# The row shuffles ahead of a state-space stage, moved from the sync engine's DMA queue to ScalarE's

## The chip, the cores and the metric

The kernel runs on one core of a Trainium2 chip. TensorE (PE), VectorE (DVE), ScalarE (ACT), GpSimd (POOL) and SyncE (SP) each run their own instruction stream and meet only at semaphores; SP computes nothing, it waits and issues DMA transfers. ACT and POOL can issue transfers too. All transfers run on the core's 16 DMA engines. In the profile the transfers that SP issues stand under queue q1, those of ACT under q10, those of POOL under q0. The metric is the device time of one execution in microseconds (us).

## The reference, cut to what matters

Two layers run over 512 prompt tokens and 64 sample tokens (8 sequences of 8), 1024 channels wide. Layer 0 mixes tokens by windowed attention, layer 1 by a diagonal complex state-space scan; each is followed by a mixture of 32 experts. Around each stands an RMS norm and a residual sum:

```
for layer in range(2):
    np_ = rmsnorm(xp, norm_mix[layer])
    mp  = attention(np_) if layer == 0 else s5_mix(np_)      # s5: u -> B u -> scan -> C h + D u -> gelu -> GLU
    xp  = xp + mp
    xp  = xp + hier_moe(rmsnorm(xp, norm_ffn[layer]))        # top 2 of 32 experts
y = rmsnorm(xp, norm_final)
```

The change lies between the expert stage of layer 0 and the state-space mixer of layer 1: at `rmsnorm(xp, norm_mix[1])`.

## The kernel before

The 576 tokens stand as five tiles (`NT`): tiles 0 to 3 hold 128 prompt tokens each, tile 4 the 64 sample tokens. `X` is the residual, `XN` (a part of the tile that the profile calls XNT) the normed rows, one token in one partition of SBUF.

**From experts to scan.** At the end of the expert stage of layer 0 (`moe(0, 4)` on every engine) these things happen.

- SP reads the experts' rows back from DRAM, five transfers in the order of `tiles(2)`, which is 4, 0, 1, 2, 3 (`rows_back`, line 514; PH or XNT from y_scratch). Behind them it issues the first two of eight blocks of state-space constants (`block_in(0)`, `block_in(1)`, by `ring_load`, line 399; 1472 KB each, 128 rows of 11776 bytes, from block_scratch).
- For each tile DVE adds the two experts' rows into `X` (line 1515), ACT squares the sum and takes the root (`norm_act`, lines 747 and 750), and DVE takes the reciprocal and writes the normed rows (`norm_dve`, lines 770 and 773), which raises the semaphore `xn_done`. DVE norms a tile only after it has updated the next one, and the last tile at once.
- The scan works on chunks of 8 tokens, so the normed rows are shuffled from one token a partition to one chunk a partition: `AL` has 72 partitions of 8 rows of 4 KB and lies in the tile that the profile calls RING. Before the change SP does this, lines 535 to 538: it waits for `xn_done` of a tile and issues one transfer RING<-XNT (512 KB, for tile 4 256 KB). A prompt tile lands on 16 partitions, every fourth of the first 64; tile 4 on the 8 partitions 64 to 71. Behind the five shuffles SP issues `block_in(2)` and `block_in(3)`, lines 539 and 540.
- The stage ends at a barrier of the four computing engines (`end_phase`, line 322; SP is not in it).

**The scan.** For each of eight blocks k, POOL gathers a part of `AL` (`u_gather`, line 727, after one wait for all five shuffles, `al_in` at line 731), PE transposes it (L1953), makes the kernel's taps (L1981) and chunk sums (L1965), ACT evacuates them (L1030, L1035, L1055), DVE adds D to the taps (L1548) and scans, SP lays the taps out as a Toeplitz matrix in eight transfers (L547, PH<-PH, 64 KB each), and PE forms the outputs (L1995, L1999). The first loads of constants are used by PE at L1943. PE fills some idle time with matmuls whose result is unused (`keep_busy`, line 1594). Blocks 4 to 7 are issued by ACT (L1023), while SP issues the Toeplitz transfers.

Two more sites of the trace serve for comparison: ACT stores normed rows to DRAM (`xt_and_store`, line 803) while SP loads expert weights, and ACT stores key and value rows while SP loads weights of the attention's output.

Of the kernel before, what the change touches and what calls it, by code (L numbers as in the profile page):

```python
# [21 lines left out]
NT = 5  # L22
ROWS = [P, P, P, P, NSEQ * DSEQ]
# [25 lines left out]
NCH = NTOK // L  # L49
PCH = SEQ // L  # L50
# [20 lines left out]
def build(nc, x_prompt, x_sample, cache_k, cache_v, st_re, st_im, norm_mix, norm_ffn, norm_final,  # L71
# [4 lines left out]
    with ctx:  # L76
        def sem(name):
            return ctx.enter_context(nc.semaphore(name))
# [7 lines left out]
        XN = XNT[:, 0:NT * D].rearrange("p (t d) -> p t d", t=NT)  # L86
# [35 lines left out]
        def bank(i, n=1):  # L122
            return PSUM[:, i:i + n, :]
# [149 lines left out]
        AL = RF[0:NCH, 0:L * D].rearrange("p (s d) -> p s d", s=L)  # L273
# [40 lines left out]
        def S(name):  # L314
            if name not in s:
                s[name] = sem(name)
            return s[name]
# [4 lines left out]
        def end_phase(eng, n):  # L322

            eng.drain().then_inc(phase, 1)
            eng.wait_ge(phase, NENG * n)
# [51 lines left out]
        def tiles(n):  # L377
            return TILES.get(n, range(NT))

        def place(n, t):  # L380

            return NT * n + list(tiles(n)).index(t)
# [5 lines left out]
        def _(sp):  # L388
# [132 lines left out]
            def block_in(k):  # L521
                ring_load(Q_SSM + k, [(slot(SLOT[Q_SSM + k])[:, 0:BLK_F], blk_d[k])])
# [9 lines left out]
            rows_back(0)  # L532
            for k in (0, 1):
                block_in(k)
            for t in tiles(2):
                sp.wait_ge(S("xn_done"), place(2, t) + 1)
                rows = AL[t:PCH:4, :, :] if t < 4 else AL[PCH:NCH, :, :]
                sp.dma_start(rows, XN[0:ROWS[t], t, :]).then_inc(S("al_in"), 16)
            for k in (2, 3):
                block_in(k)  # L540

# [199 lines left out]
        def norm_act(act, n, t):  # L741
            if n == 0:
                act.wait_ge(S(f"x_in{t}"), 16)
            else:
                act.wait_ge(S("x_updated"), place(n, t) - NT + 1)
            r = ROWS[t]
            nc.scalar.activation(XN[0:r, t, :], X[0:r, t, :], ACT.Square,  # L747
                                 accum_out=SS[0:r, n, t:t + 1]).then_inc(S("squares"), 1)
            act.wait_ge(S("squares"), place(n, t) + 1)
            nc.scalar.activation(RSTD[0:r, n, t:t + 1], SS[0:r, n, t:t + 1], ACT.Sqrt, bias=EPSC[0:r, :],  # L750
                                 scale=1.0 / D).then_inc(S("roots"), 1)
# [54 lines left out]
        def gamma_load(act, n):  # L806
            src = [norm_mix[0:1, :], norm_ffn[0:1, :], norm_mix[1:2, :], norm_ffn[1:2, :],
                   norm_final.rearrange("(o d) -> o d", o=1)][n]
            if n:
                act.wait_ge(S("xn_done"), NT * n)  # L810
            act.dma_start(GAM[:, :], src.to_broadcast([P, D])).then_inc(S("gamma_in"), 16)
# [17 lines left out]
        def _(act):  # L829
# [127 lines left out]
            def moe(layer, ph):  # L957
                gamma_load(act, 2 + 2 * layer)
                act.wait_ge(S("shifted"), 2 * layer + 1)
                nc.scalar.activation(GE, GE, ACT.Exp).then_inc(S("exps"), 1)  # L960
                act.wait_ge(S("shifted"), 2 * layer + 2)
                nc.scalar.activation(EX, EX, ACT.Exp).then_inc(S("exps"), 1)
                act.wait_ge(S("routed"), layer + 1)

                n0 = PAIRS * layer

                def tokens_out(i):
                    act.wait_ge(S("xg_transposed"), n0 + i + 1)
                    if i >= 2:
                        act.wait_ge(S("gate_up"), n0 + i - 1)  # L970
                    nc.scalar.activation(XGT[:, i % 2, :, :], bank(0, 2).rearrange("p b (c t) -> p (b c) t", c=4),  # L971
                                         ACT.Copy).then_inc(S("xgt_ready"), 1)

                def gates(i):
                    act.wait_ge(S("gate_up"), n0 + i + 1)
                    nc.scalar.activation(SG[:, i % 2, :], PSUM[:, 2 + i % 2, 0:FF], ACT.Silu).then_inc(S("silu_ready"), 1)  # L976

                def expert_rows(i):
                    b = i % 2
                    act.wait_ge(S("expert_out"), n0 + i + 1)  # L980
                    if i >= 2:
                        act.wait_ge(S(f"y_stored{b}"), 16 * (ROUNDS * layer + i // 2))
                    nc.scalar.activation(YB[:, b, 512:1024], PSUM[:, 4 + 2 * b + 1, :], ACT.Copy).then_inc(S("yb_act"), 1)

                tokens_out(0)
                for i in range(PAIRS):
                    gates(i)
                    if i + 1 < PAIRS:
                        tokens_out(i + 1)
                    if i:  # L990
                        expert_rows(i - 1)
                expert_rows(PAIRS - 1)
                act.wait_ge(S("overflow_known"), layer + 1)
                n = act.value_load(OVR[0:1, layer, 0:1], min_val=0, max_val=OVP)
                before = act.value_load(OVR[0:1, 0, 0:1], min_val=0, max_val=OVP) if layer else 0
                for b in range(2):
                    act.wait_ge(S(f"y_stored{b}"), 16 * ROUNDS * (layer + 1))
                with act.If(n > 0):
                    with act.Fori(0, OVP) as j:
                        with act.If(j < n):  # L1000
                            act.wait_ge(S("ov_pe"), (before + j) * 4 + 1)
                            nc.scalar.activation(XGT[:, 0, :, :], bank(0, 2).rearrange("p b (c t) -> p (b c) t", c=4),
                                                 ACT.Copy).then_inc(S("ov_act"), 1)
                            act.wait_ge(S("ov_pe"), (before + j) * 4 + 2)
                            nc.scalar.activation(SG[:, 0, :], PSUM[:, 2, 0:FF], ACT.Silu).then_inc(S("ov_act"), 1)
                            act.wait_ge(S("ov_pe"), (before + j) * 4 + 4)
                            nc.scalar.activation(YB[:, 0, :], bank(4, 2).rearrange("p b n -> p (b n)"), ACT.Copy
                                                 ).then_inc(S("ov_act"), 1)
                if layer == 0:
                    act.wait_ge(S("st_transposed"), 1)  # L1010
                    nc.scalar.activation(HS.rearrange("p r g s -> p r s g"),
                                         PSUM[:, 0:2, 0:NSEQ * GP].rearrange("p r (s g) -> p r s g", s=NSEQ), ACT.Copy
                                         ).then_inc(S("hs_in"), 1)
                for t in tiles(2 + 2 * layer):
                    norm_act(act, 2 + 2 * layer, t)
                end_phase(act, ph)

            moe(0, 4)

            def block_in(k):  # L1020
# [71 lines left out]
            act.wait_ge(S("h_out"), 16 * 6)  # L1092
            end_phase(act, 5)
            moe(1, 6)


# [1005 lines left out]
```

## Time and profile before

| what | us |
|---|---|
| median of 3 runs | 937.62 |
| lowest and highest run | 926.84 and 938.92 |
| span of the profiled execution, first to last instruction | 923.8 |
| stage from the rows' read-back (475.9) to the first gather for the scan (512.5) | 36.6 |

The span leaves out what lies around the instructions, so a run's time is larger than the span of its profile: the three times stand 3.0 to 15.1 us above it, the median 13.8 us. Positions in the span are given in us from its start. A row of the timeline reads: start, duration, engine, line, operation, written tile <- read tiles, shape, count and in brackets how long the engine had been idle and what ended that. "SPq" and "ACTq" are DMA issues. In the table by windows the granted clock of TensorE is given as a share of full speed (0.50 is 1.2 GHz, 1.00 is 2.4 GHz), then the mean busy share of the 16 DMA engines and what they moved.

### The profile page before, as it was taken

The page shows a single profiled execution, that of the slowest core. Times are in us where ns is not written, and L with a number is a line of the kernel's source. Part 1 is how long each engine was busy: PE and PEld are TensorE (multiplying, and loading weights), DVE is VectorE, ACT ScalarE, POOL GpSimd, SP SyncE. Part 2 cuts the span into 40 slices and gives each one's busy share as a digit, 9 for nine tenths or more (in the row PEclk, how much of TensorE's full clock was granted, in tenths as well). Part 3 has the DMA queues.
Part 4 walks back from the last instruction along what each step waited for, and adds up shares of the span by engine and source line. Part 5 has one row for each costly group of instructions (what it writes and reads, how often), then busy time and mean ns, then how long its engine had stood idle before and what let it go on. Part 6 is the DMA issues. An engine that isn't in the chain of part 4 may idle for free.

```text
span 923.8 us, 12813 instructions
## 1 busy us (share of the span) xinstructions
PE 768.5 (83%) x4895; PEld 481.0 (52%) x4895; DVE 405.7 (44%) x1001; ACT 259.9 (28%) x554; POOL 151.3 (16%) x233
## 2 busy tenths in 40 slices
PE   3899977999899898999733689799999888999730
PEld 2344445868545695555423567544345487555410
DVE  3378695867588370111128677301112162211118
ACT  6020034635111202322213355310014311322113
POOL 1020003000779001332110201000000001333110
PEclk9999996979999889999976899899999979999885
DMA  9462135000532898999869787780131296999946
GB/s 341 145 201 101 51 112 221 2 0 2 200 117 114 290 411 303 409 411 402 351 201 309 198 209 174 212 313 0 49 133 46 70 396 245 405 409 408 396 156 226
DMA packets 75381, 201.81 MB, mean 218 GB/s; under 512 B 14872, under 2 KB 29592, under 8 KB 74264
## 3 DMA queue, kind: packets, MB, share of 16 engines
q1 hardware_dynamic: 58360, 161.77, 48.7%
q0 software_dynamic: 9696, 19.75, 6.1%
q10 hardware_dynamic: 7264, 19.46, 5.8%
q8 instruction: 40, 0.66, 0.3%
q14 instruction: 21, 0.17, 0.1%
HBM read 171.64 MB, written 39.39 MB: 228 GB/s over the span
## 4 chain that ended last, share of the span: by engine, by line
PE 63%; DMA 11%; DVE 11%; ACT 6%; SPq 5%; issue 3%; POOL 0%; PEldq 0%; DVEq 0%; POOLq 0%; PEld 0%; ACTq 0%
PE PSUM L2049 14%; PE PSUM L1852 10%; PE PSUM L1637 8%; PE PSUM L1796 7%; PE PSUM L1873 5%; DMA RING<-in_moe_w_up 3%; PE PSUM L1840 3%; DMA RING<-in_attn_w_qkv 3%; DVE X L1515 2%; SPq L476 2%; PE PSUM L1727 2%; PE PSUM L1999 2%; PE PSUM L1995 2%; DVE XNT L773 2%; PE PSUM L1594 2%
## 5 line engine op out<-in xcount | busy, mean ns | idle before, releaser
L1637 PE MATMUL PSUM<-RING,XNT 128*128 128x512 f32 (+2 forms) x256 | 94.5, 567 | 4.3 <-DMA RING<-in_attn_w_qkv 3.6
L1852 PE MATMUL PSUM<-PH 128*64 128x256 f32 x448 | 85.6, 399 | 8.4 <-DMA PH<-in_moe_w_up 3.9
L671 POOL DMA_INDIRECT PH<-xn_scratch,PH x32 | 32.5, 1017 | 342.4 <-DVEq L1459 247.7
L2049 PE MATMUL PSUM<-PH,XNT 128*128 128x512 f32 (+1 forms) x220 | 88.1, 593 | 0.3 <-PE PSUM L2049 0.3
L1852 PE MATMUL PSUM<-RING,PH 128*64 128x256 f32 x384 | 69.4, 392 | 11.2 <-DMA PH<-in_moe_w_up 6.4
L1594 PE MATMUL PSUM<-ONES,IDENT 128*128 128x128 f32 x348 | 49.8, 314 | 24.1 <-DVEq L1518 23.9
L1490 DVE TENSOR_TENSOR PH<-PH,PSUM 128x128 f32<-128x128 f32 x32 | 9.2, 289 | 136.3 <-ACT PH L976 136.3
L1637 PEld LDWEIGHTS PSUM<-RING,XNT 128*128 128x128 f32 (+1 forms) x256 | 40.4, 177 | 53.9 <-issue 47.7
L1852 PEld LDWEIGHTS PSUM<-PH 128*64 128x64 f32 x448 | 51.6, 144 | 27.0 <-issue 11.9
L1796 PE MATMUL PSUM<-RING,PH 128*128 128x512 f32 (+1 forms) x160 | 62.6, 593 | 0.0
L1594 PEld LDWEIGHTS PSUM<-ONES,IDENT 128*128 128x128 f32 x348 | 48.8, 229 | 24.5 <-DVEq L1518 24.0
L2049 PEld LDWEIGHTS PSUM<-PH,XNT 128*128 128x128 f32 (+1 forms) x220 | 36.3, 179 | 47.7 <-issue 47.6
L1576 DVE TENSOR_TENSOR PH<-PSUM,PH 128x512 f32<-128x512 f32 (+1 forms) x10 | 6.9, 690 | 116.3 <-ACT PH L1085 116.3
L1852 PEld LDWEIGHTS PSUM<-RING,PH 128*64 128x64 f32 x384 | 41.6, 142 | 30.9 <-issue 15.2
L747 ACT ACTIVATE XNT<-X 128x1024 f32<-128x1024 f32 (+1 forms) x25 | 26.4, 1054 | 103.1 <-DVE X L1372 52.5
L971 ACT ACTIVATE PH<-PSUM 128x1024 f32<-128x1024 f32 x32 | 32.8, 1025 | 67.8 <-PE PSUM L1840 67.8
L680 POOL DMA_INDIRECT y_scratch<-PH x32 | 32.0, 1000 | 95.9 <-DVE PH L1485 94.4
L2049 PE MATMUL PSUM<-RING,XNT 128*128 128x512 f32 (+1 forms) x100 | 43.4, 613 | 1.3 <-ACT XNT L1063 1.3
L1485 DVE COPY PH<-PSUM 128x512 f32<-128x512 f32 x32 | 22.2, 692 | 49.6 <-PE PSUM L1873 49.6
L1796 PEld LDWEIGHTS PSUM<-RING,PH 128*128 128x128 f32 (+1 forms) x160 | 26.3, 179 | 33.2 <-issue 33.2
L1873 PE MATMUL PSUM<-PH 128*64 128x512 f32 x112 | 42.3, 604 | 0.0
L976 ACT ACTIVATE PH<-PSUM 128x128 f32<-128x128 f32 x32 | 8.9, 278 | 114.6 <-PE PSUM L1852 114.6
(378 smaller groups left out, 1366.7 us busy)
## 6 DMA issues: line engine op xcount, KB each, us to landing
PH<-in_moe_w_gate SPq DMA_DIRECT2D x28, 512.0 KB, 10.9
PH<-in_moe_w_up SPq DMA_DIRECT2D x28, 512.0 KB, 13.2
RING<-in_moe_w_gate SPq DMA_DIRECT2D x24, 512.0 KB, 11.5
RING<-in_moe_w_up SPq DMA_DIRECT2D x24, 512.0 KB, 16.0
RING<-in_moe_w_down SPq DMA_DIRECT2D x24, 512.0 KB, 16.3
PH<-in_moe_w_down SPq DMA_DIRECT2D x24, 512.0 KB, 14.8
RING<-in_attn_w_qkv SPq DMA_DIRECT2D x4, 1536.0 KB, 18.3
XNT<-in_moe_w_gate SPq DMA_DIRECT2D x12, 512.0 KB, 16.6
```

The lines of the kernel that those rows point to most:

```text
L671: pool.indirect_dma_start(out=XG[:, i % 2, :], out_offset=None, in_=xn_d[layer], in_offset=bass.IndirectOffsetOnAxis(ap=IDX[:, i:i + 1], a ...
L680: pool.indirect_dma_start(out=y_d[layer], out_offset=bass.IndirectOffsetOnAxis(ap=IDXS[:, i:i + 1], axis=0), in_=YB[:, i % 2, :], in_offse ...
L747: nc.scalar.activation(XN[0:r, t, :], X[0:r, t, :], ACT.Square, accum_out=SS[0:r, n, t:t + 1]).then_inc(S("squares"), 1)
L971: nc.scalar.activation(XGT[:, i % 2, :, :], bank(0, 2).rearrange("p b (c t) -> p (b c) t", c=4), ACT.Copy).then_inc(S("xgt_ready"), 1)
L1485: ve.tensor_copy(YB[:, b, 0:512], PSUM[:, 4 + 2 * b, :]).then_inc(S("yb_dve"), 1)
L1594: te.matmul(PSUM[:, b, 0:P], IDENT[:, :], ONES[:, :], start=True, stop=True)
L1637: last = te.matmul(PSUM[lo:hi, b0 + col // 512, col % 512:col % 512 + n], XT[:, c, t * P:t * P + r], RING[:, c // 2, (c % 2) * QKV + col:( ...
L1796: last = te.matmul(PSUM[p0:p0 + r, 4 + 2 * (t % 2) + n, :], OT[:, c, t * P:t * P + r], slot(SLOT[q])[:, (c % 3) * D + n * 512:(c % 3) * D ...
L1840: last = te.transpose(PSUM[:, c // 4, (c % 4) * P:(c % 4 + 1) * P], xg[:, c, :], IDENT[:, :])
L1852: last = te.matmul(PSUM[m * 64:(m + 1) * 64, 2 + i % 2, 0:2 * FF], XGT[:, i % 2, c, m * 64:(m + 1) * 64], gu[:, :, c, :], start=(c == 0), ...
L1873: last = te.matmul(PSUM[m * 64:(m + 1) * 64, 4 + 2 * b + n, :], HID[:, b, m, :], r, start=True, stop=True)
L2049: last = te.matmul(PSUM[p0:p0 + r, 2 * (i % 2) + w, :], XT[:, c, t * P:t * P + r], slot(SLOT[q])[:, (2 * (c % 3) + w) * 512:(2 * (c % 3) + ...
```

## The change

The five waits and shuffles leave SP's stream. SP waits once, for all 15 norms so far (`3 * NT` is the count of `xn_done` after the fifth tile), and then issues blocks 2 and 3. ACT gets the shuffles: after the square and root of each tile but the first it waits for the norm of the tile before and issues that tile's shuffle; behind the last root it issues two.

```
-            for t in tiles(2):
-                sp.wait_ge(S("xn_done"), place(2, t) + 1)
-                rows = AL[t:PCH:4, :, :] if t < 4 else AL[PCH:NCH, :, :]
-                sp.dma_start(rows, XN[0:ROWS[t], t, :]).then_inc(S("al_in"), 16)
+            sp.wait_ge(S("xn_done"), 3 * NT)
             for k in (2, 3):
                 block_in(k)
...
-                for t in tiles(2 + 2 * layer):
+                def chunk_rows(t):
+
+                    act.wait_ge(S("xn_done"), place(2, t) + 1)
+                    rows = AL[t:PCH:4, :, :] if t < 4 else AL[PCH:NCH, :, :]
+                    act.dma_start(rows, XN[0:ROWS[t], t, :]).then_inc(S("al_in"), 16)
+
+                for j, t in enumerate(tiles(2 + 2 * layer)):
                     norm_act(act, 2 + 2 * layer, t)
+                    if layer == 0 and j:
+                        chunk_rows(tiles(2)[j - 1])
+                if layer == 0:
+                    chunk_rows(tiles(2)[-1])
                 end_phase(act, ph)
```

## Rows read from the trace of the kernel before

**Rows 1.** The page: its first line.

```profile
span 923.8 us, 12813 instructions
```

**Rows 2.** The chain of waits, 470 to 610: start, us, what.

```profile
475.92 5.62 DMA PH<-y_scratch
...
502.43 9.97 DMA RING<-XNT
...
512.53 1.04 POOL PH L727
...
513.62 1.22 PE PSUM L1953 x8
...
522.50 3.19 DMA PH<-PH
```

**Rows 3.** The timeline of SP's issues, 468 to 530.

```profile
478.96 0.48 SPq L399 DMA_DIRECT2D RING<-block_scratch  x1
479.48 0.43 SPq L399 DMA_DIRECT2D PH<-block_scratch  x1
488.54 14.42 SPq L538 DMA_DIRECT2D RING<-XNT  x5
503.01 1.57 SPq L399 DMA_DIRECT2D PH<-block_scratch  x2
```

**Rows 4.** Stretches by windows: length, engines' busy time, clock, DMA share, GB/s.

```profile
476.00:477.00 1.00, 0.00 (x0) 0.00 (x0) 0.00 (x0) 0.98 (x1) 0.00 (x0) 0.50 0.00 0
477.00:478.00 1.00, 0.00 (x0) 0.00 (x0) 0.00 (x0) 0.00 (x0) 0.00 (x0) 0.50 0.95 74
...
491.00:498.00 7.00, 0.00 (x0) 0.00 (x0) 6.60 (x8) 2.89 (x6) 0.00 (x0) 0.50 1.00 422
498.00:503.00 5.00, 3.57 (x17) 3.57 (x18) 4.15 (x5) 1.44 (x3) 0.00 (x0) 0.52 1.03 120
503.00:511.00 8.00, 5.15 (x45) 4.79 (x43) 4.86 (x11) 1.02 (x1) 0.00 (x0) 1.00 1.03 211
511.00:518.00 7.00, 4.38 (x73) 3.64 (x74) 0.29 (x1) 2.35 (x7) 3.05 (x3) 0.64 1.00 414
```

**Rows 5.** Lines 538 and 803: duration of an issue, ns min/median/max, first and last start.

```profile
L538 SPq DMA_DIRECT2D RING<-XNT x5: 532/550/801, 488.5 to 502.4; - x5
...
L803 ACTq DMA_DIRECT2D xn_scratch<-XNT x10: 326/332/544, 278.0 to 744.7; - x10
```

**Rows 6.** The timeline of ACT, DVE and PE, 468 to 530.

```profile
491.12 1.06 ACT L747 ACTIVATE XNT<-X 128x1024 f32<-128x1024 f32 x1 [2.65 <-DVEq L1518]
...
496.72 2.60 DVE L1515 SCALAR_TENSOR_TENSOR X<-XNT,PH,X 128x1024 f32<-128x1024 f32 x2
...
500.59 0.29 ACT L750 ACTIVATE RSTD<-SS,EPSC 128x1 f32<-128x1 f32 x1
...
505.08 1.06 PE L1943 MATMUL PSUM<-IDENT,RING 128*128 128x128 f32 x8 [0.23 <-PEq L324]
505.98 2.40 PE L1594 MATMUL PSUM<-ONES,IDENT 128*128 128x128 f32 x20
...
517.59 0.29 DVE L1548 TENSOR_TENSOR PH<-PH 16x128 f32<-16x128 f32 x1 [7.23 <-ACT PH L1055]
```

**Rows 7.** DMA issued from 478.3 to 478.9, the last tile's rows: KB, us to landing.

```profile
XNT<-y_scratch SPq DMA_DIRECT2D x1, 1024.0 KB, 13.3
```

**Rows 8.** DMA queues, 137 to 142: packets, MB, share of 16 engines.

```profile
q1 hardware_dynamic: 462, 1.83, 91.7%
q10 hardware_dynamic: 463, 0.13, 10.7%
```

**Rows 9.** DMA queues, 537 to 540; last, SP's issues: KB, us to landing.

```profile
q10 hardware_dynamic: 97, 1.14, 97.4%
q1 hardware_dynamic: 17, 0.01, 1.0%
...
PH<-PH SPq DMA_DIRECT2D x4, 64.0 KB, 6.4
```

**Rows 10.** DMA queues, 541 to 544.

```profile
DMA packets 653, 0.65 MB, mean 216 GB/s; under 512 B 80, under 2 KB 622, under 8 KB 622
...
q1 hardware_dynamic: 616, 0.28, 69.7%
q10 hardware_dynamic: 36, 0.35, 41.2%
```

## The prediction

> **What bounds the kernel here.** I read the page first: the span is 923.8 us [rows 1]. The chain of waits then says what the end hangs on around the change [rows 2]: the expert rows come back from DRAM (issued at 475.92), DVE adds and norms five tiles, and at 502.43 the chain passes to DMA RING<-XNT, the last shuffle, for 9.97 us, until 512.40. POOL's first gather follows at 512.53, PE's transposes at 513.62. So the last shuffle's landing sets the start of the scan, and everything behind it shifts with it.
>
> Why does a 512 KB transfer take 9.97 us? The timeline of SP's issues shows what stands ahead of it [rows 3]: two blocks of 1472 KB, issued at 478.96 and 479.48, then the shuffles from 488.54 on. The windows show the pace [rows 4]: the DMA engines are saturated from before 491 until 518, share 1.00 to 1.03 in all four stretches, but at 422 GB/s until 498, then 120, 211 until 511, then 414. One queue serves in order, so these stretches can be named: blocks 0 and 1 until 498.0, the shuffles from 498.0 to 511.0 (13.0 us), blocks 2 and 3 until 518.0. The last shuffle's data are through at 511.0 and it is seen landed 1.4 us later. The shuffles are late because of the DMA engines, not because of who issues them: the first was issued at 488.54 and began to move at 498.
>
> **The change, part by part.**
>
> *Issues.* Five waits and five issues leave SP; an issue took 532 to 801 ns there, and ACT's own issues took 326 to 544 ns [rows 5]. None is on the path on ACT: each shuffle stands behind a root, and ACT is idle 2.65 us before the next square, waiting for DVE's sums [rows 6]. The norm that a shuffle waits for is done some 2.6 us before that square can start, so an issue of 0.8 us still fits. Behind ACT's wait are queued the next square and root, then the barrier. Without the 2.65 us of cover DVE would wait for the root, at up to 0.8 us for each of four tiles, 3.2 us. The last two issues stand behind the root of 500.59; the last can't start before the last norm (502.4) and ends near 503.0. The barrier opens just before PE's 505.08, and PE comes last to it, so ACT has 2 us of room. The shuffles are thus issued when they were: about 488.5, 492.7, 496.8, 501.0 and 502.4. POOL's queue holds nothing but the one wait for all five. Cost and gain of the issues: 0.
>
> *Blocks 2 and 3.* They no longer stand behind the last shuffle on SP: issued at 502.45 in place of 503.01, 0.56 us sooner, and, what matters more, on a queue of their own.
>
> *Order of service.* Before, all transfers were served in SP's order. Now the shuffles are in ACT's queue and compete with the rows' read-back and blocks 0 to 3 in SP's. A transfer's data begin about 1.1 us after its issue (475.92 [rows 2]; share 0.00, then 0.95 from 477 on [rows 4]). So the first shuffle may move from 489.6 on in place of 498: that is the gain offered. The price is that blocks 2 and 3, which came after all shuffles, now get turns from 503.6 on.
>
> How two queues share is seen elsewhere: while ACT stored rows and SP loaded weights, q1 got 462 packets and q10 463, although they moved 1.83 and 0.13 MB [rows 8]: turns go by packets, one for one, whatever their size. A prompt tile's shuffle is 128 rows of 4 KB, a block 128 rows of 11776 bytes, so a shuffle and a block that meet end together. Blocks cost 7.0 us for 256 packets, 0.0273 us each; shuffles 13.0 us for 576, 0.0226 us each on the mean [rows 4]. From 491 to 503.6 the engines do 12.6 us of work: blocks 0 and 1 (7.0), tile 4's 64 packets (1.4), and 4.2 us of prompt shuffles, 186 packets. At 503.6 there remain 512 - 186 = 326 shuffle packets and the 256 of blocks 2 and 3. Turn by turn, 256 pairs take 256 x 0.050 = 12.8 us, and 70 shuffle packets follow, 1.6 us: the end is 518.0. The work is what it was; only now the last shuffle ends with it, at 518.0 in place of 511.0: +7.0 us.
>
> The Trainium skill, page DMA: Bandwidth & Descriptors, section Queues, rings and completion order, says that each DMA engine goes round-robin between the queues that have work, a packet of several descriptors at a time. By that rule, too, the last shuffle alternates with blocks 2 and 3 and the sum is the +7.0; [rows 8] agree with equal turns.
>
> *Bounds.* (1) Overlap. Shuffles alone move at 211 GB/s, loads at 414 [rows 4]. If mixing filled the gap, the 2.96 + 2.29 + 2.93 MB of these stretches would pass at 418 GB/s in 19.6 us, end 510.6, about 0 us of change. If nothing overlaps, +7.0. The nearest row is another transfer from SBUF to SBUF beside a block: 541 to 544 the two queues together moved 216 GB/s [rows 10]; no overlap. But a Toeplitz transfer is narrower than a shuffle, so I give back 1.5 of the 7 and take **+5.5 us**. (2) Preference. If ACT's queue were served first, the last two shuffles (512 KB each, 2.5 us at 211) would run from 502.1 to 507.1: -3.9 us. If SP's were, the last is still through by 518.0. Tile 4's 64 packets at the 120 GB/s of their stretch cost 2.2 us in place of 1.4; with the blur of all these prices I add 1.5 above: -3.9 to +8.5.
>
> *What hides it, what comes next.* Nothing hides a later landing: PE ends its filler matmuls at 508.38, then waits until 513.62 [rows 2, 6]; DVE is idle 7.23 us before 517.59 [rows 6]. Delay goes on one for one through POOL, PE, ACT's taps and the Toeplitz transfers. Block 0 is needed at 505.08, 10 us after its data before. The last tile's rows landed 13.3 us after an issue near 478.4, at 491.7 [rows 7]; DVE takes them up at 496.72 [rows 6]: 5 us of cover, against at most 2.2 us of tile 4's shuffle among them. If that cover were gone, all later norms and the barrier would come later by the excess.
>
> **Sum.** Span 923.8 + 5.5 = 929.3. The median of the runs stands 13.8 us above the profiled span, and I take what lies around as unchanged: 937.62 + 5.5 = **943.1 us**.
>
> **Rivals.**
>
> A, *hidden anyway*: the queues overlap, shuffles reach their old landing, change within 2 us, 937.6. For it: 422 against 211 GB/s [rows 4] leaves room. Against it: [rows 10]. The Trainium skill, same page, section Issuing engines are not separate DMA queues, says that issuing from several engines saves only the sequencer's issue time, since all run on the same engines and interleave. By that rule alone the sum is 0, for the issue time saved on SP lies beside the DMA backlog; no run yet shows it here.
>
> B, *faster*: the shuffles get ahead of the blocks in ACT's queue. For it: from 537 to 540 ACT's block took 97 of 114 packets while SP's small transfers from SBUF to SBUF waited, 6.4 us to landing [rows 9] against the 3.19 of [rows 2]; turns can be long, and a queue can be shut out. Against it: from 541 to 544 it was the other way, 616 packets for q1 and 36 for q10 [rows 10]. It decides if the last shuffle's data are through before 511.0. Price -3.9, and PE's wait of 5.2 us shrinks, so that its clock, 1.00 until 511 and 0.64 on the mean behind it [rows 4], need not fall: another 1 us. 937.6 - 4.9 = 932.7.
>
> C, *slower on another place*: tile 4's shuffle, to 8 partitions alone, blocks the engines for the rows of tile 3 beyond 496.72. It decides above 5 us of delay; with 2 us of excess on top of +7.0 the time is 946.6.
>
> **Chances.** Forecast (landing 3 to 8.5 us later) 0.60; A 0.20; B 0.17; C 0.03. The likeliest case's own range is 940.6 to 946.1. Cases of both signs hold chance, and the runs shown go 10.8 us below their median, so the range is 931 to 947. About 2%, 18.8 us, is what a measurement of this kernel can tell from no change; no case reaches it, for the whole of the shuffles' 13.0 us and the 5 us of idle PE are less. Faster by over 2%: 0.01; within: 0.97; slower: 0.02.
>
> **What would show it.** Right, if the changed kernel's chain of waits passes to the shuffle at about 502.4 and leaves it at 516 to 520; if q10 and q1 have similar packet counts from 504 on; if ACT's squares start when they did; if SP's issues of blocks 2 and 3 stand at 502.5; and if the delay from POOL's first gather to the GLU is the same. Wrong, if the stretch from 504 on moves over 300 GB/s with both queues (A), if POOL's first gather starts before 512 (B), or if DVE waits for y_scratch before a later tile than the first (C). A queue that is served by bytes and not by packets would spoil the sum as well.

## The result and the profile after

| | before | changed |
|---|---|---|
| median of the runs, us | 932.28 (4 runs, 926.84 to 938.92) | 937.32 (4 runs, 935.59 to 939.35) |
| span of the profiled execution, us | 923.8 [rows 1] | 937.6 |

The ratio of changed to before is 1.0093, with a 95% interval of 1.0049 to 1.0137: slower by 8.7 us (4.6 to 12.8), and within 2%. The medians of the table lie only 5.0 us apart, because the four runs before fall into two pairs (926.84 and 926.94, 937.62 and 938.92); the ratio compares fast runs alone, and the later runs of the kernel before (medians 929.22 and 930.87) lie nearer to it. The time lies in the predicted range and the direction is the forecast one; the range of 931 to 947 holds no change at all as well, so it tests little, and the errors in the sum are taken apart below.

The first line of the page of the changed kernel:

```profile
span 937.6 us, 12814 instructions
```

Its chain of waits from 501 on (start, us, what):

```profile
501.92 20.20 DMA RING<-XNT
522.24 1.04 POOL PH L724
...
532.23 3.34 DMA PH<-PH
```

The last norm ends almost where it did, at 501.9 in place of 502.4. The piece of the chain that waits for the last shuffle is 20.20 us long, where it was 9.97 [rows 2]. POOL, PE and the Toeplitz transfers follow it as before.

The timeline of the changed kernel, three of ACT's issues and two of its squares, SP's issue of blocks 2 and 3, and PE's first work behind the barrier:

```profile
488.03 1.21 ACTq L1015 DMA_DIRECT2D RING<-XNT  x1
490.60 1.06 ACT L744 ACTIVATE XNT<-X 128x1024 f32<-128x1024 f32 x1 [2.65 <-DVEq L1525]
...
494.75 1.06 ACT L744 ACTIVATE XNT<-X 128x1024 f32<-128x1024 f32 x1 [2.67 <-DVEq L1525]
...
500.46 1.99 ACTq L1015 DMA_DIRECT2D RING<-XNT  x2
...
501.91 0.81 SPq L399 DMA_DIRECT2D PH<-block_scratch  x2
...
504.49 1.06 PE L1950 MATMUL PSUM<-IDENT,RING 128*128 128x128 f32 x8 [0.23 <-PEq L324]
```

The shuffles are issued within half a us of their old times, the squares still wait 2.65 and 2.67 us for DVE, and PE, idle for 0.23 us before its first work behind the barrier as in [rows 6], is still the last to come to it. So nothing of the loss is issue time.

How the two queues shared the DMA engines in the changed kernel (q1 SP's, q10 ACT's: packets, MB, share of 16 engines), first 491 to 492, where q1 is alone, then 492 to 498, 498 to 503, 505 to 507 and 511 to 520:

```profile
q1 hardware_dynamic: 35, 0.41, 97.7%
...
DMA packets 157, 1.29 MB, mean 215 GB/s; under 512 B 16, under 2 KB 16, under 8 KB 64
q1 hardware_dynamic: 109, 1.10, 92.0%
q10 hardware_dynamic: 48, 0.20, 12.6%
...
q1 hardware_dynamic: 81, 0.95, 73.8%
q10 hardware_dynamic: 81, 0.30, 20.8%
...
q10 hardware_dynamic: 110, 0.39, 97.7%
q1 hardware_dynamic: 7, 0.00, 0.4%
...
q1 hardware_dynamic: 208, 2.14, 74.7%
q10 hardware_dynamic: 188, 0.68, 21.8%
```

81 packets against 81 and 208 against 188: in these stretches the queues take turns packet for packet, although a block's packet is nearly three times as large as a shuffle's. It is not so everywhere: from 492 to 498 the counts are 109 to 48, and from 505 to 507 SP's queue moved next to nothing. From 511 on blocks 2 and 3 run beside the last shuffles to the end. And between 492 and 498, where tile 4's shuffle met the blocks, both together moved 215 GB/s: blocks alone had moved 422 [rows 4].

Windows of the changed kernel (columns as in [rows 4]):

```profile
511.00:520.00 9.00, 0.00 (x0) 0.00 (x0) 0.00 (x0) 0.00 (x0) 0.00 (x0) 0.57 0.97 314
520.00:522.00 2.00, 0.00 (x0) 0.00 (x0) 0.00 (x0) 0.00 (x0) 0.00 (x0) 0.50 0.20 79
```

From 511 to 522 no computing engine does anything; the kernel waits for DMA alone.

### The profile page after: what moved, and what is told of

Read it like the earlier page. It is cut to its first block, busy times and chain, and to the rows that moved or that the text cites. A ratio compares the mean times of both kernels' runs of the same rounds, so it can differ in the third digit from the quotient of the medians.

```text
span 937.6 us, 12814 instructions
## 1 busy us (share of the span) xinstructions
PE 770.5 (82%) x4895; PEld 483.0 (52%) x4895; DVE 405.6 (43%) x1001; ACT 260.0 (28%) x554; POOL 151.4 (16%) x233
## 4 chain that ended last, share of the span: by engine, by line
PE 59%; DMA 12%; DVE 10%; SPq 8%; ACT 6%; issue 2%; PEldq 0%; POOL 0%; DVEq 0%; PEld 0%; POOLq 0%; ACTq 0%
PE PSUM L2056 13%; PE PSUM L1644 8%; PE PSUM L1859 8%; PE PSUM L1803 7%; SPq L476 4%; PE PSUM L1880 4%; DMA RING<-in_moe_w_up 4%; DMA RING<-in_attn_w_qkv 3%; PE PSUM L1847 2%; PE PSUM L1601 2%; DMA RING<-XNT 2%; DVE X L1522 2%; SPq L487 2%; PE PSUM L2002 2%; PE PSUM L2006 2%
## 5 line engine op out<-in xcount | busy, mean ns | idle before, releaser
L1601 PEld LDWEIGHTS PSUM<-ONES,IDENT 128*128 128x128 f32 x348 | 49.2, 230 | 24.1 <-DVEq L1525 23.6
```

What stands on the lines that cost most here:

```text
L1601: te.matmul(PSUM[:, b, 0:P], IDENT[:, :], ONES[:, :], start=True, stop=True)
```

## The experiments

All compare one place: the first gather, counted from the end of the last norm, which itself wanders by some 3 us between profiles (e8 and e9 put a transfer ahead of the rows' read-back, and in them it comes some 3 us later after the read-back than in the others). All columns but the last come from the chain of waits of one profile each.

| kernel | first gather | first Toeplitz set landed | GLU's first matmul | ratio of runs to before |
|---|---|---|---|---|
| before | 10.1 | 23.3 | 99.0 | |
| before, again | 10.5 | 23.6 | 103.1 | one run |
| changed | 20.3 | 33.7 | 112.1 | 1.0093 (1.0049 to 1.0137) |
| e1, blocks 2 and 3 held | 12.7 | 26.6 | 106.0 | 1.0042 (0.9996 to 1.0087) |
| e2, blocks 0 to 3 first | 17.3 | 30.5 | 106.5 | 1.0101 (1.0026 to 1.0177) |
| e3, block 1 behind | 6.3 | 22.5 | 109.6 | 0.9997 (0.9960 to 1.0035) |
| e4, ACT, blocks 1 to 3 held | 6.6 | 23.9 | 101.8 | 1.0047 (0.9998 to 1.0096) |
| e5, block 3 behind Toeplitz | 6.1 | 18.6 | 98.5 | 0.9927 (0.9896 to 0.9958) |
| e6, blocks 2 and 3 on ACT | 16.2 | 29.3 | 119.6 | 1.0059 (1.0023 to 1.0095) |
| e8, SP, tile 4 out of the way | 6.6 | – | – | one run |
| e9, ACT, tile 4 out of the way | 11.9 | – | – | one run |

### What the order alone costs: e2 and e1

e2 is the kernel before with all four blocks ahead of the shuffles, on SP's one queue: the last shuffle ends last, and nothing is mixed.

```
-            for k in (0, 1):
+            for k in (0, 1, 2, 3):
                 block_in(k)
...
-            for k in (2, 3):
-                block_in(k)
```

> The kernel before, all issues on SP, but blocks 2 and 3 ahead of the five shuffles in SP's queue. T1: the order of service alone costs what blocks 2 and 3 take, 7.0 us: shuffles run from about 505 to 518, gather near 519.5, total +7 us, ratio 1.007. If the changed kernel's +10.2 us at the gather is more than this, the rest (about 3 us) is the price of mixing two queues and not of the order. T2: with ScalarE's queue out of it there is no loss that comes from the queue; the loss here is then of another kind, and T2 expects the changed kernel's pace in mixed stretches (250 to 314 GB/s) nowhere in it.

The chain of waits of e2:

```profile
499.88 17.20 DMA RING<-XNT
517.20 1.04 POOL PH L725
```

Three of its windows, columns as in [rows 4]:

```profile
499.00:502.00 3.00, 3.00 (x20) 3.00 (x20) 0.85 (x1) 0.00 (x0) 0.00 (x0) 0.67 1.04 436
503.00:507.00 4.00, 3.18 (x28) 2.99 (x27) 3.70 (x8) 1.02 (x1) 0.00 (x0) 1.00 1.04 118
507.00:516.00 9.00, 0.00 (x0) 0.00 (x0) 1.08 (x3) 0.00 (x0) 0.00 (x0) 0.73 0.91 193
```

The gather comes 7.2 us later than before (17.3 against 10.1), with blocks at 436 GB/s and shuffles at 118 and 193, much as in [rows 4]. The order of service is worth what the prediction gave it, +7.0. The changed kernel's gather is 3.0 us later still.

e1 is the changed kernel with blocks 2 and 3 held until all shuffles have landed; blocks 0 and 1 still share the engines with the shuffles.

```
-            sp.wait_ge(S("xn_done"), 3 * NT)
+            sp.wait_ge(S("al_in"), 16 * NT)
             for k in (2, 3):
                 block_in(k)
```

> The changed kernel, but SP waits for the landing of all five shuffles before it issues blocks 2 and 3. Theory T1 (turns): the shuffles lose time because blocks 2 and 3 take every second packet from 504 on, and blocks 0 and 1 before that. Without blocks 2 and 3, some 290 of the 576 shuffle packets are left at 507 as in the changed kernel, and go at 50 a us: data through near 513, POOL's first gather near 513 to 514, total within 3 us of the kernel before (ratio 0.997 to 1.003). Theory T2 (ScalarE's queue itself, its issues or its place, is slow, whatever else is queued): the gather stays near 522 and the ratio near 1.009. Theory T3 (nothing but scatter of the runs): ratio 1.00, and a gather that does not differ from the changed kernel's 522.2.

The chain of waits of e1:

```profile
501.14 12.55 DMA RING<-XNT
```

12.7 us: 7.6 of the 10.2 go with blocks 2 and 3. The other 2.6 remain, although by the turns alone e1 does the work of before by the same moment. What is left in e1 that before lacks is the other queue, which e4 tests next, and the shuffles' meeting with blocks 0 and 1. The ratio of 1.0042 lies just above the 0.997 to 1.003 that was expected.

### Is it ACT's queue? e4, e3 and e6

e4 takes the shuffles on ACT and leaves only block 0 ahead; e3 does the same with the shuffles on SP. Diffs against the changed kernel and against before:

```
-            for k in (0, 1):
-                block_in(k)
-            sp.wait_ge(S("xn_done"), 3 * NT)
-            for k in (2, 3):
+            block_in(0)
+            sp.wait_ge(S("al_in"), 16 * NT)
+            for k in (1, 2, 3):
                 block_in(k)
```

```
-            for k in (0, 1):
+            for k in (0,):
                 block_in(k)
...
-            for k in (2, 3):
+            for k in (1, 2, 3):
                 block_in(k)
```

> The changed kernel, but only block 0 is issued ahead on SP; blocks 1 to 3 wait for the landing of all shuffles. T1: from about 495 on the shuffles in ScalarE's queue run alone, each as it is normed, the last issued at 502 and through near 506 to 507; gather near 508, total -5 us, ratio 0.995 or below. T2: no gain over the kernel before, ratio 1.005 or above, because the queue is slow by itself.

> The kernel before, all issues on SP, but block 1 behind the shuffles, with blocks 2 and 3; only block 0 is ahead. T1: the shuffles start when block 0 is through, about 494.6, take 13.0 us as before and end near 507.6, gather near 509; PE hardly idles (its filler ends at 508.4), so its clock stays at 1.00; total -4 us, ratio 0.996, or 0.994 with the clock. Rival: the shuffles' 13 us are set by the norms, not by the engines, and the end of block 1's data at 514 delays the second scan block: ratio 1.00.

The chain of waits of e4:

```profile
500.43 6.47 DMA RING<-XNT
```

Its DMA queues from 495 to 506:

```profile
q10 hardware_dynamic: 553, 1.99, 91.5%
q1 hardware_dynamic: 2, 0.00, 0.0%
```

With ACT's queue alone the gather stands at 6.6 us, with SP's at 6.3 (e3): the queue itself is not slower. By the ratio alone one would have judged otherwise: 1.0047 misses the 0.995 of T1 and is nearly the 1.005 of T2. The gather and the queue counts contradict T2. In e4's profile the early gather is lost further on, where the first Toeplitz set, now behind blocks 1 to 3 on SP's queue, lands at 23.9 us; e3 shows the same below. e6 is the mirror of the change: the shuffles stay on SP, and blocks 2 and 3 go to ACT's queue.

```
-            for k in (2, 3):
-                block_in(k)
...
                     norm_act(act, 2 + 2 * layer, t)
+                if layer == 0:
+                    act.wait_ge(S("xn_done"), 3 * NT)
+                    for k in (2, 3):
+                        q = Q_SSM + k
+                        act.wait_ge(S("ring_free"), freed(q))
+                        act.dma_start(slot(SLOT[q])[:, 0:BLK_F], blk_d[k]).then_inc(S(f"ring_full{SLOT[q]}"), 16)
```

> The kernel before with the queues exchanged: the shuffles stay on SP behind blocks 0 and 1, and blocks 2 and 3 are issued by ScalarE behind its last root and the last norm. Theory T1 (two queues take turns, whichever is which): from 503.6 on blocks 2 and 3 take every second packet from the shuffles, of which two thirds are left then; the last shuffle lands with the last block, gather 17 to 20 us after the last norm in place of 10.1, ratio 1.007 to 1.012. Theory T4 (ScalarE's queue yields to SP's; that is why the changed kernel's shuffles were late): the shuffles on SP are served first, gather at 10 to 11 us after the last norm, ratio 1.00.

The chain of waits of e6:

```profile
499.50 16.01 DMA RING<-XNT
```

ACT's issue of blocks 2 and 3, and its DMA queues, first from 500 to 504, then from 505 to 511:

```profile
499.51 1.22 ACTq L1019 DMA_DIRECT2D PH<-block_scratch  x2
...
q1 hardware_dynamic: 228, 0.84, 103.5%
...
q10 hardware_dynamic: 120, 1.41, 73.3%
q1 hardware_dynamic: 131, 0.48, 25.6%
```

Now SP's packets are the shuffles, and they suffer in the same way: 131 against 120, gather at 16.2 us, a little below the 17 to 20 expected, and a ratio of 1.0059 where 1.007 to 1.012 was. Neither queue has the right of way. Once both queues move data they take turns, and a shuffle row that takes a turn with a block row waits for 11776 bytes. But the turns began late: issued at 499.51, ACT's blocks moved nothing from 500 to 504.

### The 3 us beyond the order: e8 and e9

Tile 4's shuffle goes to 8 partitions; in [rows 4] the stretch from 498 to 503, in which it lies, moved 120 GB/s, and the rest of the shuffles 211. In both kernels it is replaced by a transfer of the raw sample tokens to the same place, ahead of the rows' read-back, which comes later by much the same in both. Both thus leave out the norm of the sample tokens ahead of the scan. e8 is otherwise the kernel before, e9 the changed one, whose loop on ACT leaves out tile 4 in the same way.

```
             overflow(0)
+            sp.wait_ge(S("all_stored"), 1)
+            sp.dma_start(AL[PCH:NCH, :, :], x_sample.rearrange("b t d -> (b t) d")).then_inc(S("al_in"), 16)
             rows_back(0)
...
-            for t in tiles(2):
+            for t in tiles(2)[1:]:
```

> The kernel before, with tile 4's shuffle replaced by a transfer of the raw sample tokens to the same 8 partitions, on SP ahead of the rows' read-back (so the sample tokens enter the scan unnormed). The four prompt shuffles stay on SP, behind blocks 0 and 1. Whatever the theory, tile 4's 64 packets leave the stretch behind the blocks: at the 0.0179 us a packet of 503 to 511 (8.0 us for 447 packets) the 512 prompt packets take 9.2 us, so the first gather starts about 7 us after the last norm in place of 10.1. It is the yardstick for the next kernel.

> The changed kernel with the same early transfer in place of tile 4's shuffle; the four prompt shuffles stay on ACT. What is asked is where the 3 us beyond the order of service come from (the gather 10.2 us later than before, against 7.2 where all blocks go first on one queue). Order alone, as in the prediction: from 491 to 503.6 the engines pass blocks 0 and 1 (7.0 us) and 313 shuffle packets at 0.0179, 199 are left and meet 256 block packets, 199 x 0.0273 = 5.4 us. If the dear mixing is that of tile 4's shuffle with blocks: the first gather comes 5.4 us (4.5 to 6.4) later than in the kernel just before, relative to the last norm, and no stretch between 492 and 503 moves under 270 GB/s with both queues in it. If every mixing of shuffles with blocks is dear: 8.4 us later (7 to 9.5).

The chain of waits of e8:

```profile
507.68 6.43 DMA RING<-XNT
514.23 1.10 POOL PH L729
```

The chain of waits of e9:

```profile
504.75 11.73 DMA RING<-XNT
```

Its DMA queues, first from 498 to 502, then from 506 to 512:

```profile
DMA packets 200, 1.17 MB, mean 294 GB/s; under 512 B 22, under 2 KB 22, under 8 KB 142
q10 hardware_dynamic: 128, 0.49, 54.1%
q1 hardware_dynamic: 72, 0.68, 49.7%
...
q1 hardware_dynamic: 108, 1.27, 65.2%
q10 hardware_dynamic: 160, 0.59, 33.7%
```

The piece of the chain grows by 5.3 us from e8 to e9 (11.73 - 6.43). Expected were 5.4 if only the order of service is left to pay for, and 8.4 if every mixing of shuffles with blocks costs extra. And the mixed stretches of e9 cost what their parts cost alone, at 414 and 211 GB/s [rows 4]: 0.68 / 0.414 + 0.49 / 0.211 = 4.0 us of 4, and 1.27 / 0.414 + 0.59 / 0.211 = 5.9 us of 6; those of e6 come near it, 1.41 / 0.414 + 0.48 / 0.211 = 5.7 us of 6. The same sum for the changed kernel from 492 to 498 gives 1.10 / 0.414 + 0.20 / 0.211 = 3.6 us of 6. The second sign asked for, no stretch of both queues under 270 GB/s, holds for 498 to 502 as a whole (294), not for its second half, where ACT's queue was nearly alone (193). So the 3 us go with tile 4's shuffle: in e9, without it, they are gone, to within the 0.4 us by which one kernel's gather repeats (e7 below).

Where they fall is less clear. From 492 to 503 the changed kernel takes 3.7 us more than its parts (2.4 until 498, then 1.3 of 5 us). But tile 4's shuffle is dear without any blocks too: from 498 to 503 the kernel before needs 0.60 / 0.211 = 2.8 us and takes 5 [rows 4]. That leaves 1.5 of the 3 us for its meeting with blocks 0 and 1; the rest is spread behind 503 (0.6 from 511 to 520). And e9 is not e8 with nothing but the queue changed: its norms come later, and so its shuffles meet blocks 0 and 1 for a shorter time than those of the changed kernel. That blocks 0 and 1 cost extra beside any shuffle is made unlikely by the sums, but not excluded. The rows also show which packets are slow: from 492 to 498 the 109 of SP's queue took 92.0% of 16 engines' time, 0.81 us each, against 0.45 us for the 35 from 491 to 492, and the shuffle's 48 only 12.6%, 0.25 us each. The blocks are slowed while tile 4's shuffle is among them; why is not shown.

### Where a gain can be had: e3 and e5

e3 also shows the loss of an early gather. Its chain of waits, with the last shuffle, the two longest issues of the first Toeplitz set, and that set's landing:

```profile
500.38 6.13 DMA RING<-XNT
...
514.03 1.88 SPq L547
515.95 1.65 SPq L547
518.28 4.61 DMA PH<-PH
```

PE's wait for that set, in the timeline of e3:

```profile
522.94 1.13 PE L1995 MATMUL PSUM<-PH,XNT 128*72 128x128 f32 x4 [5.51 <-DMA PH<-PH]
```

The gather is 3.8 us earlier than before, but blocks 1 to 3 now lie ahead of the Toeplitz transfers on SP's queue: two issues are held for 1.9 and 1.6 us (0.6 otherwise), the set lands at 22.5 us where it landed at 23.3, and the ratio is 0.9997. The 0.996 expected of T1 was missed, and the rival's 1.00 came out, though not by the wait that the rival had named: PE waits 5.51 us for the set, and no longer for constants than in the kernel before (0.89 us). e5 sends block 3 behind the first Toeplitz set.

```
-            for k in (0, 1):
+            for k in (0,):
...
-            for k in (2, 3):
+            for k in (1, 2):
...
                                  ).then_inc(S(f"toeplitz{k % 3}"), 16)
+                if k == 0:
+                    block_in(3)
```

> All issues on SP: block 0, the five shuffles, blocks 1 and 2, the first Toeplitz set, block 3, the other Toeplitz sets. Theory T1: with only block 0 ahead the gather starts 6.3 us after the last norm in place of 10.1 (as in the run with block 1 behind the shuffles), and what that run gave back, the first Toeplitz set queued behind blocks 1 to 3 (landed 22.5 us after the last norm, 23.3 in the kernel before), is not given back here, as blocks 1 and 2 are through 12.6 us after the last norm: the set lands near 19, the first outputs start 4 us earlier, and the scan ends 4 us earlier; ratio 0.994 to 0.997. Rival: the scan's own pace (its waits for later blocks and its clock) takes the 4 us back further on, ratio 1.00.

The first line of the page of e5:

```profile
span 919.9 us, 12813 instructions
```

Its chain of waits:

```profile
498.94 5.92 DMA RING<-XNT
504.98 1.07 POOL PH L729
...
514.31 3.21 DMA PH<-PH
```

SP's issues in its timeline:

```profile
509.69 5.90 SPq L547 DMA_DIRECT2D PH<-PH  x8
515.64 0.59 SPq L399 DMA_DIRECT2D PH<-block_scratch  x1
```

The set lands at 18.6 us in place of 23.3, and the runs show 923.64 us (12 runs) against 930.87 (22), ratio 0.9927 (0.9896 to 0.9958), a little better than the 0.994 to 0.997 expected. It beats both kernels, with every shuffle on SP.

### How far one profile can be trusted: e7

> The kernel before, unchanged, for a second profile. If the runs' scatter of 921 to 941 us comes from the scan, the time from the last norm to the GLU's first matmul (98.98 us in the first profile) differs by several us here; if it comes from elsewhere, that time stays within 1 us and the expert stages differ. T1 expects the gather again 10.1 us after the last norm, since nothing in the order of service has changed.

The chain of waits of this second profile of the kernel before:

```profile
499.46 10.37 DMA RING<-XNT
509.95 1.04 POOL PH L727
...
602.51 2.93 PE PSUM L2049 x3
```

One of its windows:

```profile
545.00:555.00 10.00, 9.67 (x120) 7.12 (x119) 2.25 (x6) 2.61 (x7) 0.00 (x0) 0.71 0.45 65
```

The gather repeats within 0.4 us. The last norm comes 3.0 us earlier, and from the gather to the GLU it takes 92.6 us where the first profile had 88.9. Two things of the scan differ: the second Toeplitz set lands 8.48 us after its last issue, where it took 6.67, and behind that longer wait PE's granted clock is 0.71 on the mean of ten microseconds (0.51 from 545 to 551, that is 1.2 GHz, then 1.00), where the first profile has 1.00 in its place. From the GLU to the end all profiles took 322 to 324 us. The profiles of e3 and e6 are of runs among the longest of theirs (933.93 of 924.80 to 934.63, and 943.14, the highest of ten), so their figures for the GLU stand for those runs and not for the kernels.

## Why the prediction was right, and where it was not

**Issues cost nothing: right.** The first of ACT's took 1.21 us, above the 0.8 that SP's longest gave, but the 2.65 us of cover in front of the squares held it. SP issued blocks 2 and 3 as the last norm ended, at 501.91.

**Turns one for one: right where both queues move data.** 81 to 81, 208 to 188, and mirrored in e6. The sign named for it, similar counts from 504 on, was not met as it stands: from 504 to 522 q10 had 478 packets and q1 300, since blocks 2 and 3 moved only after 507. The Trainium skill, page DMA: Bandwidth & Descriptors, section Queues, rings and completion order, says the engines go round-robin between queues; the trace agrees.

**Data 1.1 us after an issue: wrong on busy engines.** The first shuffle, issued at 488.03, was to move at 489.6 by the prediction; q1 was still alone from 491 to 492. In e6 ACT's blocks took over 4 us. Blocks 2 and 3 were to get turns from 503.6 on and moved after 507, in part because blocks 0 and 1 stood ahead of them in SP's queue. By the turns the sum hardly feels it, because shuffles and blocks end together either way.

**The order of service, +7.0: right.** e2 measured 7.2 with nothing mixed, and blocks 2 and 3 account for 7.6 between e1 and the changed kernel.

**The give-back of 1.5 us for overlap: wrong, in sign too.** The gather came 10.2 us later (20.3 against 10.1), not 5.5, and above the bound of 8.5 for the landing. There is no overlap: e9's stretches are sums of their parts. On top came about 3 us that go with tile 4's shuffle among blocks. The prediction had read the 120 GB/s of that stretch and priced it at 0.8 us, as if the packets cost the same wherever they fall.

**Landing at 516 to 520: missed.** The chain leaves the shuffle at 522.12.

**Criterion A, over 300 GB/s from 504 on with both queues: badly set.** 511 to 520 moved 314 GB/s and e9's 506 to 512 moved 310 without any gain. A mix of 414 and 211 passes 300 by turns alone; overlap would have shown near the 418 of bound (1). Rival A itself falls with the gather. The Trainium skill, same page, section Issuing engines are not separate DMA queues, says that transfers of all engines interleave and only issue time is saved; the trace agrees on that, but the sum of 0 drawn from it leaves out the order that one queue had given.

**Rivals B and C: not seen.** The last shuffle was not through before 511.0. Among DVE's waits of the changed kernel from 476 to 504, y_scratch appears ahead of the first tile alone.

**The delay from the gather to the GLU: not settled by one profile.** It was 91.7 us against 88.9, but the second profile of before has 92.6.

**The base, 937.62 us: too high.** It was the median of three runs that spread over 12 us; four runs gave 932.28, and the later comparisons 929.22 (25 runs) and 930.87 (22). In the same way "13.8 us lie around the span" was scatter of the runs: the profiled run of the changed kernel took 939.35 us at a span of 937.6, 1.8 us around it. Of the 5.8 us between the forecast of 943.1 and 937.32, 5.3 are the base (937.62 against 932.28). The change of 5.5 us lies inside the 4.6 to 12.8 that the runs give, below their 8.7 and the 10.2 of the gather; the two errors have opposite signs. That the forecast time came as near as it did is therefore in part luck: the direction and the turns were right, the size of the change was too small and the base too high.

## What to carry to other kernels

When the DMA engines are saturated, as here, a second issuing queue brings nothing forward: it gives away the order of the first, and a late, urgent transfer then shares turns with bulk loads that could have waited. Keep urgent transfers and loads in one queue, sorted by when each is needed, and after every gain look at what now stands behind the bulk in that queue (e3 gained 3.8 us and lost it there, e5 kept it). Base a sum on the profiled run's own time and on several runs, since a median of three can be off by as much as the change.

## What was not expected of the hardware

- A shuffle to 8 partitions slows what is served beside it. With blocks between its packets the engines moved 215 GB/s (492 to 498), where the sum of the parts would have needed 3.6 of the 6 us, and a packet of SP's queue took 0.81 us in place of 0.45. Alone it is slow as well, 120 GB/s [rows 4]. In e9's two stretches, with it gone, mixing was additive to 0.2 us. The cause is not shown.
- A queue that is given work while the other fills the engines starts late. ACT's first shuffle was issued at 488.03, and SP's queue was still alone from 491 to 492; in e6 ACT's blocks were issued at 499.51, and SP's was alone from 500 to 504. That is 4 us and more, where 1.1 us was seen on quiet engines [rows 2, 4]. Blocks 2 and 3 of the changed kernel, issued at 501.91, moved nothing from 505 to 507 while ACT's queue moved 110 packets; by the count of its bytes SP's queue was through with blocks 0 and 1 soon after 504. Why is not shown.
